# Two decoder layers on one core: another order of VectorE's and ScalarE's work inside the attention pairs

## What was changed

It moves calls inside pair (and one in the prologue before the loop), on ScalarE (first four parts) and VectorE (the others). On ScalarE the squares of q and the high half of v go to the pair's start, ahead of two weight splits and mix_slabs; ya_round goes behind gelu_u; in the end of the pair yc_round goes ahead of softplus_hi. On VectorE softplus_lo leaves the end of a pair for the start of the next, behind the evacuation of q (in the last pair behind scaled 1), followed by fold_lo, square_lo and v_rest; split 3 comes behind these. k_rest goes ahead of the convolution; attention_lo and with_u go ahead of ya_rest and the gate's evacuation.

```diff
--- before.py
+++ after.py
@@ -1024,11 +1024,13 @@
                         af(flat(yb_hi), N0[:, :], ACT.Copy).then_inc(yb_hi_ok, 1)
 
 
+                    if not last:
+                        head_square(heads + 3, QT)
+                    act.wait_ge(misc_done, m0 + M_T + 1)
+                    af(v_both[:, :, 0, :], misc[:, :].rearrange("p (n c) -> p n c", c=HD), ACT.Copy).then_inc(v_hi_ok, 1)
                     split_hi(at, 3)
                     mix_slabs()
                     split_hi(at, 4)
-                    act.wait_ge(misc_done, m0 + M_T + 1)
-                    af(v_both[:, :, 0, :], misc[:, :].rearrange("p (n c) -> p n c", c=HD), ACT.Copy).then_inc(v_hi_ok, 1)
                     if last:
                         split_hi(at, 5)
                         attention_exp(h3)
@@ -1050,7 +1052,6 @@
                         ln_exp_table()
                         return
                     nch = l * CHAINS + (j * 2 + 3)
-                    head_square(heads + 3, QT)
                     split_hi(at, 5)
 
                     attention_exp(h3)
@@ -1077,9 +1078,9 @@
                     k_round()
 
                     attention_exp(h3 + 3)
-                    ya_round()
                     split_hi(at, 9)
                     gelu_u()
+                    ya_round()
                     split_hi(at, 10)
                     yb_round()
                     ln_exp_table()
@@ -1088,8 +1089,8 @@
                     softplus_logs(h3 + 6)
                     yc_half(m0 + M_E1)
                     fold_halves(h3 + 6)
+                    yc_round(heads + 1, j, 1)
                     softplus_hi(h3 + 6)
-                    yc_round(heads + 1, j, 1)
                     fold_round(heads + 2)
 
                 ln_exp_table()
@@ -1474,11 +1475,12 @@
                         dve.sem_inc(misc_free, 1)
 
 
-                    fold_lo(heads)
-                    split_lo(at, 3)
                     if last:
                         scaled(at, 1, S0[:, :])
+                        softplus_lo(h3)
+                        fold_lo(heads)
                         v_rest()
+                        split_lo(at, 3)
                         split_lo(at, 4)
                         scaled(at, 2, S1[:, :])
                         split_lo(at, 5)
@@ -1509,8 +1511,11 @@
                     scaled(at, 1, QT[:, :])
                     dve.drain()
                     dve.sem_inc(qk_raw, 1)
+                    softplus_lo(h3)
+                    fold_lo(heads)
+                    square_lo(l * 6 + j * 2)
                     v_rest()
-                    square_lo(l * 6 + j * 2)
+                    split_lo(at, 3)
                     split_lo(at, 4)
 
                     dve.wait_ge(k_ok, pairs + 1)
@@ -1539,18 +1544,18 @@
                     scaled(at, 5, S2[:, :])
                     split_lo(at, 8)
 
+                    k_rest(heads + 4)
                     convolution()
                     mixed(m0 + M_MIX, j1)
-                    k_rest(heads + 4)
                     split_lo(at, 9)
 
                     scaled(at, 6, S2[:, :])
                     dve.drain()
                     dve.sem_inc(u_raw, 1)
+                    attention_lo(h3 + 3)
+                    with_u(pairs)
                     ya_rest()
-                    attention_lo(h3 + 3)
                     scaled(at, 7, flat(gates))
-                    with_u(pairs)
                     split_lo(at, 10)
                     yb_rest()
 
@@ -1561,7 +1566,6 @@
                     softplus_sum(h3 + 6)
                     yc_add(heads + 1, 1)
                     fold_sums(heads + 2)
-                    softplus_lo(h3 + 6)
                     yc_rest(heads + 1, j, 1)
 
                 def mixed(n_misc, j1):
@@ -1582,7 +1586,6 @@
                 dve.sem_inc(v_raw, 1)
                 softplus_sum(l * 24)
                 fold_sums(l * 8)
-                softplus_lo(l * 24)
                 with dve.Fori(0, PAIRS - 1) as j:
                     pair(j, False, m0 + j * M_PAIR)
                 m0 = m0 + (PAIRS - 1) * M_PAIR
```

## What the kernel has to compute

```
h = RMSNorm(x);  a_b, a_c, a_x, s_u, s_v, q, k, v, gates = split(h @ w_in)
ya = a_b * conv3(a_c * a_x)                                  # 512 channels
yb = gelu(s_u) * (tril(w_s) @ layernorm(gelu(s_v)) + b_s)    # chunks of 128 tokens, 4 groups
qh, kh = RMSNorm per head (8 heads of 64) of q, k
z = qh @ kh / 8;  mask: key < query
a = exp(log_sigmoid(z) + sum over later keys of log_sigmoid(-z));  yc = a @ v
x = x + (sum_i sigmoid(gates_i + b) * (y_i @ w_branch_i)) @ w_o
x = x + (silu(h2 @ w_gate) * (h2 @ w_up)) @ w_down           # h2 = RMSNorm(x), 2816 wide
```

## Where the time went without the edit

| | |
|---|---|
| median of three runs | 1680.28 us |
| the profiled execution's own time | 1679.15 us |
| its span, first to last instruction | 1677.4 us |
| mean granted TensorE clock | 0.998 |
| PE busy | 1659.0 us (99%), 7528 products |
| DVE busy | 971.1 us (58%) |
| ACT busy | 788.0 us (47%) |
| chain that ended last | PE 78%, DVE 9%, ACT 5% |
| DMA | 162.20 MB, mean 97 GB/s |

### Profiler output for the unedited kernel

One profiled execution on the slowest core, in us unless ns is written; L12 is line 12 of the kernel. 1 busy time (PEld: TensorE's weight loads), 2 busy tenths in 40 slices (PEclk: granted clock), 3 DMA queues, 4 the chain that ended last, 5 costly groups with the idle time before them and its releaser, 6 DMA issues.

```text
span 1677.4 us, 21983 instructions
## 1 busy us (share of the span) xinstructions
PE 1659.0 (99%) x7528; PEld 1377.4 (82%) x7528; DVE 971.1 (58%) x1260; ACT 788.0 (47%) x1115; POOL 72.9 (4%) x65
## 2 busy tenths in 40 slices
PE   8999999999999999999999999999999999999999
PEld 7878788888888888888887887888888888888887
DVE  6887878545554434434648878774555544344344
ACT  6688777433353222223456787873333422232231
POOL 1200000000020000000131000000001200000000
PEclk9999999999999999999999999999999999999999
DMA  5222222232223222222333122222323222222223
GB/s 189 89 76 88 88 75 82 88 100 99 95 100 99 89 100 100 92 97 100 114 126 101 63 88 85 76 84 88 104 90 103 98 100 90 98 100 96 92 100 126
DMA packets 49153, 162.20 MB, mean 97 GB/s; under 512 B 5712, under 2 KB 5968, under 8 KB 49104
## 3 DMA queue, kind: packets, MB, share of 16 engines
q1 hardware_dynamic: 46656, 157.34, 27.6%
q10 hardware_dynamic: 2448, 4.23, 0.7%
HBM read 155.26 MB, written 2.10 MB: 94 GB/s over the span
## 4 chain that ended last, share of the span: by engine, by line
PE 78%; DVE 9%; ACT 5%; DVEq 3%; issue 2%; ACTq 1%; DMA 0%; SPq 0%
PE bank L487 24%; PE bank L491 24%; PE bank L488 24%; DVEq L1510 1%; DVE w_lo L1197 1%; PE z L488 1%; PE z L491 1%; PE z L487 1%; DVE t_s L1216 1%; ACTq L846 1%; ACT t_s L845 1%; DVE s_lo L1221 1%; ACT t_s L848 1%; DVEq L1518 1%; ACT fold L861 0%
## 5 line engine op out<-in xcount | busy, mean ns | idle before, releaser
L487 PE MATMUL bank<-xg_hi,w_hi 128*128 128x512 f32 x1584 | 623.1, 393 | 0.0
L488 PE MATMUL bank<-xg_lo,w_hi 128*128 128x512 f32 x1584 | 618.8, 391 | 0.0
L797 ACT ACTIVATE w_hi<-raw 128x1024 fp32r<-128x1024 f32 (+1 forms) x294 | 303.3, 1033 | 454.3 <-DMA raw<-in_w_units 453.4
L491 PE MATMUL bank<-xg_hi,w_lo 128*128 128x512 f32 x1584 | 391.7, 389 | 0.0
L1197 DVE TENSOR_TENSOR w_lo<-raw,w_hi 128x1024 fp32r<-128x1024 f32 (+1 forms) x294 | 359.9, 1225 | 39.1 <-ACT w_hi L797 20.9
L487 PEld LDWEIGHTS bank<-xg_hi,w_hi 128*128 128x128 f32 x1584 | 298.6, 189 | 61.6
L488 PEld LDWEIGHTS bank<-xg_lo,w_hi 128*128 128x128 f32 x1584 | 298.6, 189 | 61.1
L491 PEld LDWEIGHTS bank<-xg_hi,w_lo 128*128 128x128 f32 x1584 | 297.3, 188 | 61.8
L1202 DVE TENSOR_TENSOR S<-bank,rstd 128x512 f32<-128x512 f32 x152 | 105.0, 691 | 257.2 <-PE bank L491 255.4
L487 PE MATMUL bank<-mid_hi,w_hi 128*128 128x512 f32 x474 | 184.6, 390 | 0.0
L488 PE MATMUL bank<-mid_lo,w_hi 128*128 128x512 f32 x474 | 184.4, 389 | 0.0
(11 more groups left out here) (202 smaller groups left out, 1618.4 us busy)
## 6 DMA issues: line engine op xcount, KB each, us to landing
raw<-in_w_units SPq DMA_DIRECT2D x278, 512.0 KB, 3.2
raw<-in_w_units SPq DMA_DIRECT2D x20, 256.0 KB, 2.8
xT<-in_x SPq DMA_DIRECT2D x8, 256.0 KB, 6.2
mix_hi<-yb_hi ACTq DMA_DIRECT2D x8, 256.0 KB, 2.3
mix_lo<-yb_lo ACTq DMA_DIRECT2D x8, 256.0 KB, 2.4
out_x<-xT SPq DMA_DIRECT2D x7, 256.0 KB, 4.2
ln_g<-in_sgu_ln_g SPq DMA_DIRECT2D x2, 256.0 KB, 4.3
ln_b<-in_sgu_ln_b SPq DMA_DIRECT2D x2, 256.0 KB, 4.9
```

What stands on the lines that cost most here:

```text
L487: mm(dst[:, :], wh[:, k0 + k, :], his[k], start=(k % per == 0), stop=False)
L488: mm(dst[:, :], wh[:, k0 + k, :], los[k], start=False, stop=False)
L491: return mm(dsts[k // per][:, :], wl[:, k0 + k, :], his[k], start=False, stop=(k % per == per - 1))
L797: af(w_hi[at.slot(c)][:, 0:kc, :], raw[at.slot(c)][:, 0:kc, :], ACT.Copy).then_inc(hi_done, 1)
```

## Forecast, written ahead of the run

It took the pairs' period to be set by the round through VectorE and ScalarE, not TensorE; 1.15 + 1.93 + 1.92 + 3 x 0.33 = 6.0 a layer, plus layer 2's 1.5 of half clock, total 13.5, gave 1667, range 1664.2 to 1672.3.

## Measured

New time over old: 0.9916, so faster.

The changed kernel takes 1666.02 us (median of four runs, 1665.44 to 1666.61) against 1680.3; the ratio is 0.9916, 95% interval 0.9898 to 0.9933. The profiled execution took 1665.44 and spans 1663.7.

The account below looks back on a forecast made before the run.

Parts of the forecast that it names:

- Pair 0: First pair of each layer: the cumulation (cum) starts 0.9 late, k's squares are ready at 95.4 against 96.56, gain 1.15.
- Pairs 1 and 2: Later pairs of each layer: no hold left at the squares, gains of 1.93 and 1.92, plus 0.33 each at scores.
- F, the fold's slot: VectorE's slot after fold_sums, from which later steps are counted; in pair 1 to move from 140.99 to 138.57.
- the margin: Slack in pairs 1 and 2 before k's squares, the tightest condition, hold TensorE: 0.1 on a sum of ten pitches.
- u's 1.27: u's product (with_u) on VectorE comes 1.27 us earlier, and all of it reaches the slot after the fold sums.
- ya's chain: With k_rest ahead of the convolution it comes 1.4 later, hidden because its first reader is the merge stage.
- The gain of pair 0's round: The 1.15 gained at k's squares in pair 0, carried over to bring pair 1's slot after the fold sums earlier.
- The half clock: Layer 2 loses a net 1.5 to TensorE at 1.2 GHz after a hold; taken to go with the waits.
- (1): Rival: the round through VectorE and ScalarE still binds every pair, held at k's squares; about 1670.7; chance 0.12.
- (2): Rival: no change, q's squares are released but the hold moves whole to the cumulation; 1680; chance 0.07.
- (3): Rival: slower, a longer wait at q's evacuation (QT) holds the cumulation and k's squares in each pair; 1685.7; chance 0.03.
- (4): Rival: every hold goes, k's squares in pair 0 too; gain 14.1, 1666.2; chance 0.10.

Follow-up runs that it names:

- qt_behind: Changed kernel with q's evacuation moved on VectorE behind the softplus low half and fold_lo; 1679.12 us.
- u_late: Changed kernel with u's product alone put back behind the gate's evacuation on VectorE, ScalarE as in the changed kernel; 1671.04 us.
- start_only: Changed kernel with the middle of the pair as before: k_rest, u's product, ya_rest and ya_round in their old places; 1672.65 us.
- yc_back: Changed kernel with yc_round (yc's high half) behind the softplus high half again; 1666.16 us.
- k_only: Kernel before with only k_rest moved ahead of the convolution; 1684.77 us.
- u_back: Changed kernel with the old order around u's product: gelu behind ya's high half, the product behind the gate; 1678.92 us.
- sq_k_first: Changed kernel with the low half of unit 5's weight split moved behind k's squares on VectorE; 1664.75 us.
- one_table: Changed kernel without the table load ahead of the first logs of a layer; 1663.99 us.

## Looking back

### Why the prediction was right

**The sum.** Forecast 6.0 in layer 1 and 7.5 in layer 2, measured 5.85 and 7.15; time 1667 against 1666.02, where 0.7 of the profiled execution's gain is the chance of its start. The profiled execution was the fastest of its four. The median gained 14.3, where the two layers of the profiles gained 13.0: the 0.7 of the start, and 0.6 because the median of before lies 1.13 over its profiled run and that of the changed kernel 0.58. So the median agrees with the forecast within 1 us in part by chance; the layers' 5.85 and 7.15 are the better test.

**Pair 0.** Forecast: cum 0.9 late, k's squares at 95.4, gain 1.15. Measured (with 0.70 added for the start): cum at 87.58, 1.14 late, k's squares at 95.65, gain 0.91. The term that was mis-sized is the slot behind the fold sums: s_lo stood there 0.54 after the last fold sum began, QT stands 0.74 after it (82.55 to 83.29). This 0.2 is most of what both came late by (0.29 and 0.24). It does not belong to QT: in qt_behind s_lo itself stands there and begins 0.72 after (83.15 to 83.87). What differs from before is that the slot is now the first of the loop's body, where it was the last ahead of the loop. That this is the cause isn't shown: yc_lo, which isn't the first of the body, also stands 0.66 behind the last fold sum (137.31 to 137.97), where s_lo stood 0.54 behind it in the kernel before (140.45 to 140.99).

**Pairs 1 and 2.** F, the fold's slot, was to come at 138.57 and came at 138.67 (137.97 + 0.70); that k's squares are the tightest condition and that the margin is about 0.1 was right in kind, the slack is 0.27. Gains of 1.93 + 0.33 and 1.92 + 0.33 were forecast, 2.28 and 2.34 measured. u_late and start_only show that without u's 1.27 the condition fails, and about by the amount that the sum has: u_late's period is 1.02 longer, which is 1.27 less the slack.

**What was priced at nothing.** yc_round: shown (yc_back). The splits behind q's squares on ScalarE: no product waits for them. That ya's chain, 1.4 later, is hidden, and that ya_round follows it behind gelu, was stated in passing, and it bears 7.9 us: k_only and u_back show that k_rest's move costs 1.1 a pair unless ya_round is moved as well. The prediction's step holds for the kernel as changed; its reason (its first reader is the merge stage) was incomplete, as what matters is what stands behind it on ScalarE.

**A step that was too narrow.** The gain of pair 0's round was carried over from k's squares on VectorE. qt_behind shows the round's longer leg on ScalarE. In the changed kernel the two legs end within 0.6 us of each other (VectorE's first step of the norm at 150.77 waits 0.55 for ScalarE's chain), and ScalarE's leg became shorter by 1.2 (11.2 to 9.98), where the prediction had 1.15 from VectorE's. That the two agree is luck: the number came out right, the leg was the wrong one.

**The half clock.** It was taken to go with the holds, and the profiled execution has none in the pairs. Equal holds have unequal ends: 2.20 at q's squares of pair 0 in layer 1 leaves the kernel before at full clock and k_only at 0.69:

```profile
90.50:96.00 5.50, 5.50 (x19) 4.34 (x18) 4.60 (x7) 5.20 (x12) 0.00 (x0) 0.69 0.00 0
```

By the Trainium skill (TensorE: Matmul & The Clock Gate, What's actually happening) the gate's phase against the kernel varies from run to run. This pair of rows agrees with it, and so do the runs of one kernel: those of the kernel before have a mean granted clock from 0.995 (runs of 1680.1 us and more) to 0.999 (runs of 1678.5 and less). So how much of a median's gain is half clock changes with the runs; that it goes with the holds agrees with the changed kernel's four runs, all at 1.0.

**Rivals.** (1) would show a hold at k's squares in pairs 1 and 2, (2) a wait at cum there: neither is in the trace. (3) wanted a wait for unit 1 at QT: VectorE takes QT up at 138.69 without one. (4) wanted k's squares free in pair 0 too; they are held there (0.24), and it took sq_k_first to free them.

### What to carry to other kernels

When one engine is 99% busy and is yet held, find whether its holds or a round through the other engines sets the period: lengthen or slow the busy engine once (here half clock did it, 0.81 instead of 1.77 of hold) and see whether the next hold shrinks. Then price an edit by what it does to that round, in the queues of all engines on it, and not by the hold it removes. An operation that waits long on an in-order queue must not stand ahead of one that another full queue wants: here one ACTIVATE in the wrong place, with the VectorE step that reads it, cost 7.9 us, more than the edits at the pair's start gained alone (6.9: start_only's 1672.65 against 1679.53 for the kernel before in the runs beside it).

### What was not expected of the hardware

A table load by hand costs its 1.28 us though the set it names is in place (one_table: ScalarE shows the loads of the kernel before at 42.50 and 74.30 with no other between them, and without the second the logs start 1.42 earlier). s_lo, as the first instruction of the loop's body, begins 0.72 us after the start of a 64x256 operation with a drain behind it, where ahead of the loop it took 0.54. Whether the loop costs this is open: yc_lo, at the end of the body, took 0.66, and a kernel with the loop unrolled was not tried.
